# First feed-forward norm: factor multiplied behind the up projection on GpSimd, operand halves made during the output projection

## The edit

The reciprocal root `rinv` no longer multiplies the operand of the up projection. The halves `h_hi` and `h_lo` are made of `x` times the gain, each block as soon as the output projection has updated it, between the other work of ScalarE and VectorE there; `xn` and the whole-f32 first pair go. `rinv` is multiplied into each pair's up sum (`us`, 128 x 388) on GpSimd, and `mid` waits for that. TensorE's sum of squares stands behind the first seven blocks of the first two up units, and the order of the splits and of the loop over pairs is changed on ScalarE and VectorE.

```diff
-WHOLE_PAIRS = (0,)
-WHOLE = ([U_UP0 + 2 * i + k for i in WHOLE_PAIRS for k in range(2)] + [U_UP1 + GT * i + GT - 1 for i in range(2, NG)]
+WHOLE = ([U_UP1 + GT * i + GT - 1 for i in range(2, NG)]
          + list(range(U_DN1, U_END)))
...
-        OUT0_SPLITS = {0: (U_S, U_S + 1), 2: (U_S + 2,), 4: (U_S + 3,)}
-        BEFORE_NORM1 = range(U_UP0, U_UP0 + 2)
-        AFTER_NORM1 = range(U_UP0 + 2, U_UP0 + AHEAD)
+        OUT0_SPLITS = {0: (U_S, U_S + 1), 1: (U_S + 2,), 2: (U_S + 3,)}
+        UP0_EARLY = {3: U_UP0 + 0, 4: U_UP0 + 1, 6: U_UP0 + 2}
+        UP0_LATER = range(U_UP0 + len(UP0_EARLY), U_UP0 + AHEAD)
...
@@ GpSimd @@
+            for i in range(FC):
+                pool.wait_ge(rinv_ready, 2)
+                pool.wait_ge(u_summed, i + 1)
+                two = us[i % 2][:, :, :]
+                g.tensor_tensor(two, two, rinv[:, 0:WIN0].unsqueeze(1).broadcast_to([P, 2, WIN0]), ALU.mult).then_inc(u_scaled, 1)
...
@@ ScalarE @@
             for c in range(KC):
                 act.wait_ge(x_updated, c + 1)
+                gained_hi(1, c)
                 square_block(1, c, x[:, c, NORM_X[1]])
-            for u in BEFORE_NORM1:
+                if c in UP0_EARLY:
+                    hi(UP0_EARLY[c])
+            for u in UP0_LATER[0:2]:
                 hi(u)
             roots(1)
-            for c in range(KC):
-                act.wait_ge(xn_ready, c + 1)
-                s.activation(h_hi[:, c, :], xn[:, c, :], ACT.Copy).then_inc(hi_ready, 1)
             s.activation(warm[:, :], eps_col[:, :], ACT.Gelu_apprx_tanh)
-            for u in AFTER_NORM1:
+            for u in UP0_LATER[2:3]:
                 hi(u)
...
             def mid(i):
 
-                act.wait_ge(u_summed, i + 1)
+                act.wait_ge(u_scaled, i + 1)
...
+            up_low(0)
+            for u in UP0_LATER[3:]:
+                hi(u)
             for i in range(FC):
                 hi(U_UP0 + 2 * i + AHEAD)
-                up_low(i)
                 if i:
+                    up_low(i)
                     gelu(i - 1)
                 hi(U_UP0 + 2 * i + AHEAD + 1)
-                mid(i)
                 if i:
                     y_hi_part(i - 1)
+                mid(i)
...
@@ VectorE @@
                 x_add(c, c % 4, U_OUT0 + c + 1, slice(0, WIN0))
+                h_lo_part(1, c)
                 if c >= 2:
                     add_square(1, c - 1)
+                if c - 1 in UP0_EARLY:
+                    lo(UP0_EARLY[c - 1])
             add_square(1, KC - 1)
-            for u in BEFORE_NORM1:
+            for u in UP0_LATER[0:2]:
                 lo(u)
             inverses(1)
-            dve.wait_ge(rinv_ready, 2)
-
-            def norm1_lo(c):
-                dve.wait_ge(hi_ready, KC + c + 1)
-                v.tensor_tensor(h_lo[:, c, :], xn[:, c, :], h_hi[:, c, :].bitcast(F32), ALU.subtract).then_inc(lo_ready, 1)
-
-            for c in range(KC):
-                v.scalar_tensor_tensor(xn[:, c, :], x[:, c, :], gain_at(1, c), rinv[:, 0:WIN0], ALU.mult,
-                                       ALU.mult).then_inc(xn_ready, 1)
-                if c:
-                    norm1_lo(c - 1)
-            norm1_lo(KC - 1)
-            for u in AFTER_NORM1:
+            for u in UP0_LATER[2:3]:
                 lo(u)
...
+            up_sum(0)
+            for u in UP0_LATER[3:]:
+                lo(u)
             for i in range(FC):
+                if i:
+                    up_sum(i)
+                    product(i - 1)
                 lo(U_UP0 + 2 * i + AHEAD)
-                up_sum(i)
-                lo(U_UP0 + 2 * i + AHEAD + 1)
-                if i:
-                    product(i - 1)
-                conv(i)
                 if i:
                     y_lo_part(i - 1)
+                conv(i)
+                lo(U_UP0 + 2 * i + AHEAD + 1)
...
@@ TensorE @@
-            for m in range(UP):
-                u = U_UP0 + m
-                if m == 0:
-                    sum_squares(1)
-                if m >= 4:
-                    pe.wait_ge(u_summed, m // 2 - 1)
-                if u in WHOLE:
...
+            def up0_blocks(m, blocks):
+                if blocks[0] == 0:
+                    if m >= 4:
+                        pe.wait_ge(u_summed, m // 2 - 1)
+                    pe.wait_ge(w_lo_ready, splits_to(U_UP0 + m))
+                for c in blocks:
+                    if m < 2:
+                        pe.wait_ge(lo_ready, KC + c + 1)
+                    ins = both(m % 4, w_parts(U_UP0 + m, c), h_parts[:, c, :, :], c == 0, c == KC - 1)
+                if blocks[-1] == KC - 1:
                     ins.then_inc(unit_done, 1)
...
+            for m in range(2):
+                up0_blocks(m, range(7))
+            sum_squares(1)
+            for m in range(2):
+                up0_blocks(m, range(7, KC))
+            for m in range(2, UP):
+                up0_blocks(m, range(KC))
```

More of the change, by code:

```diff
@@ L263, in trunk @@
         f0 = ExitStack()
-        xn = sb("xn", [P, KC, WIN0], F32, f0)
         u_lo = [sb(f"u_lo{k}", [P, 2, WIN0], F32, f0) for k in range(2)]
@@ L353, in trunk @@
         consts = sem("consts")
-        xn_ready = sem("xn_ready")
+        u_scaled = sem("u_scaled")
         hi_ready = sem("hi_ready")
@@ L773, in up_low @@
                 act.wait_ge(unit_done, U_UP0 + 2 * i + 2)
-                if i in WHOLE_PAIRS:
-                    if i:
[L777 to L781, removed]
                 if i >= 2:
@@ L1075, in _ @@
                 x_add(c, c % 4, U_OUT0 + c + 1, slice(0, WIN0))
+                h_lo_part(1, c)
                 if c >= 2:
                     add_square(1, c - 1)
+                if c - 1 in UP0_EARLY:
+                    lo(UP0_EARLY[c - 1])
             add_square(1, KC - 1)
-            for u in BEFORE_NORM1:
+            for u in UP0_LATER[0:2]:
                 lo(u)
             inverses(1)
-            dve.wait_ge(rinv_ready, 2)
-            def norm1_lo(c):
-                dve.wait_ge(hi_ready, KC + c + 1)
-                v.tensor_tensor(h_lo[:, c, :], xn[:, c, :], h_hi[:, c, :].bitcast(F32), ALU.subtract).then_inc(lo_ready, 1)
-            for c in range(KC):
-                v.scalar_tensor_tensor(xn[:, c, :], x[:, c, :], gain_at(1, c), rinv[:, 0:WIN0], ALU.mult,
-                                       ALU.mult).then_inc(xn_ready, 1)
-                if c:
-                    norm1_lo(c - 1)
-            norm1_lo(KC - 1)
-            for u in AFTER_NORM1:
+            for u in UP0_LATER[2:3]:
                 lo(u)
             def up_sum(i):
-                if i in WHOLE_PAIRS:
-                    return
-                dve.wait_ge(u_half, sum(k not in WHOLE_PAIRS for k in range(i + 1)))
+                dve.wait_ge(u_half, i + 1)
                 if i:
@@ L1477, in _ @@
                 out0(c, order).then_inc(unit_done, 1)
-            for m in range(UP):
-                u = U_UP0 + m
-                if m == 0:
-                    sum_squares(1)
-                if m >= 4:
-                    pe.wait_ge(u_summed, m // 2 - 1)
-                if u in WHOLE:
[L1487 to L1491, removed]
-                    ins.then_inc(unit_done, 1)
[L1493 to L1499, removed]
+            def up0_blocks(m, blocks):
[8 more added lines that the diff above has]
+                if blocks[-1] == KC - 1:
+                    ins.then_inc(unit_done, 1)
+            for m in range(2):
[5 more added lines that the diff above has]
+                up0_blocks(m, range(KC))
             for c in range(KC):
```

## What the kernel has to compute

```python
def rms_norm(x, g):
    y = x * lax.rsqrt(jnp.mean(x * x, axis=-1, keepdims=True) + EPS)
    return y * g

def conv_ffn(h, w_up, conv_w, conv_b, w_down):       # w_up: 1024 x 5632
    T = h.shape[1]
    u = h @ w_up
    up = jnp.pad(u, ((0, 0), (CONV_WIDTH - 1, 0), (0, 0)))
    c = conv_b + sum(up[:, i:i + T] * conv_w[i] for i in range(CONV_WIDTH))
    g, val = jnp.split(c, 2, axis=-1)
    return (jax.nn.gelu(g) * val) @ w_down

x = x + mixer(rms_norm(x, norm_mix[0]))              # ends in the output projection
x = x + conv_ffn(rms_norm(x, norm_ffn[0]), ...)
```

## Baseline

| | |
|---|---|
| time, median of 3 runs | 507.29 us (505.52 to 509.82) |
| profiled execution: its time | 510.06 us |
| profiled execution: span of the slowest core | 508.3 us |
| spans of the 8 cores | 497.5 to 508.3 us |
| PE busy | 475.6 us, 94% |
| DVE busy | 347.3 us, 68% |
| ACT busy | 323.3 us, 64% |
| POOL busy | 16.7 us, 3% |
| DMA | 101.73 MB, mean 200 GB/s |
| chain that ended last | PE 76%, DVE 11%, ACT 5%, SPq 3%, issue 3%, DMA 2% |

### Its profile

One profiled execution on the slowest core, in us unless ns is written; L12 is line 12 of the kernel. 1 busy time (PEld: TensorE's weight loads), 2 busy tenths in 40 slices (PEclk: granted clock), 3 DMA queues, 4 the chain that ended last, 5 costly groups with the idle time before them and its releaser, 6 DMA issues.

```text
span 508.3 us, 7666 instructions; the slowest of 8 cores (497.5 to 508.3 us)
## 1 busy us (share of the span) xinstructions
PE 475.6 (94%) x2847; PEld 384.5 (76%) x2847; DVE 347.3 (68%) x617; ACT 323.3 (64%) x539; POOL 16.7 (3%) x38
## 2 busy tenths in 40 slices
PE   6979999999989896999999999999998799999994
PEld 5864778888768796989999999999777455555431
DVE  3854381212672885899999998877796479988312
ACT  5846761523267871878888887656686599887322
POOL 3002030000010100000000000000000000000000
PEclk7996859999999999799999999999998899999998
DMA  7994022322330169999855565799997384899950
GB/s 205 307 320 158 1 83 62 105 84 84 88 99 23 43 177 324 324 307 347 289 169 163 147 173 163 220 323 334 316 328 241 116 270 144 273 318 340 335 183 21
DMA packets 31143, 101.73 MB, mean 200 GB/s; under 512 B 3505, under 2 KB 4674, under 8 KB 31106
## 3 DMA queue, kind: packets, MB, share of 16 engines
q1 hardware_dynamic: 30738, 100.37, 62.1%
q10 hardware_dynamic: 368, 0.87, 0.6%
HBM read 100.96 MB, written 0.26 MB: 199 GB/s over the span
## 4 chain that ended last, share of the span: by engine, by line
PE 76%; DVE 11%; ACT 5%; SPq 3%; issue 3%; DMA 2%; DVEq 0%; ACTq 0%
PE ps L1286 21%; PE ps L1279 10%; PE ps L1288 10%; PE ps L1280 10%; PE ps L1281 10%; PE ps L1666 4%; DVE w_lo L949 3%; PE ps L1521 3%; DMA w_raw<-w_mix 2%; ACT w_hi L650 2%; DVE sbA L1017 2%; PE ps L1362 2%; SPq L576 1%; PE ps L1363 1%; DVE rinv L965 1%
## 5 line engine op out<-in xcount | busy, mean ns | idle before, releaser
L949 DVE TENSOR_TENSOR w_lo<-w_raw,w_hi 128x1024 fp32r<-128x1024 f32 (+2 forms) x161 | 181.2, 1152 | 70.1 <-ACT w_hi L650 69.9
L650 ACT ACTIVATE w_hi<-w_raw 128x1024 fp32r<-128x1024 f32 (+2 forms) x161 | 156.5, 997 | 58.1 <-PE ps L1281 45.8
L1286 PE MATMUL ps<-h_parts,w_hi 128*128 128x388 f32 x336 | 98.7, 364 | 1.2 <-DVE us L1106 1.2
L1288 PE MATMUL ps<-h_parts,w_lo 128*128 128x194 f32 x336 | 85.2, 254 | 0.0
L1286 PEld LDWEIGHTS ps<-h_parts,w_hi 128*128 128x128 f32 x336 | 63.4, 189 | 1.8 <-DVE us L1106 1.4
L1288 PEld LDWEIGHTS ps<-h_parts,w_lo 128*128 128x128 f32 x336 | 64.3, 191 | 0.0
L1286 PE MATMUL ps<-y,w_hi 128*128 128x384 f32 x176 | 50.5, 361 | 0.0
L1288 PE MATMUL ps<-y,w_lo 128*128 128x192 f32 x176 | 44.0, 250 | 0.0
L1279 PE MATMUL ps<-h_hi,w_hi 128*128 128x194 f32 (+1 forms) x112 | 38.7, 345 | 4.2 <-DVE w_lo L945 2.1
L1279 PE MATMUL ps<-w_hi,h_parts 128*66 128x512 f32 (+1 forms) x102 | 42.4, 416 | 0.0
L1280 PE MATMUL ps<-w_lo,h_parts 128*66 128x512 f32 (+1 forms) x102 | 39.2, 384 | 0.0
(11 more groups left out here) (244 smaller groups left out, 788.0 us busy)
## 6 DMA issues: line engine op xcount, KB each, us to landing
w_raw<-w_up SPq DMA_DIRECT2D x88, 512.0 KB, 8.5
w_raw<-w_mix SPq DMA_DIRECT2D x52, 512.0 KB, 8.0
w_raw<-w_down SPq DMA_DIRECT2D x22, 512.0 KB, 9.2
w_raw<-w_down SPq DMA_DIRECT2D x16, 384.0 KB, 3.7
w_raw<-w_down SPq DMA_DIRECT2D x16, 320.0 KB, 3.0
xv<-xT SPq DMA_DIRECT2D x8, 256.0 KB, 8.0
x<-xT SPq DMA_DIRECT2D x1, 776.0 KB, 16.8
bias_sb<-bias ACTq DMA_DIRECT2D x1, 576.0 KB, 9.7
```

The lines of the kernel that those rows point to most:

```text
L650: s.activation(w_hi[split_slot(u)][:, 0:cols], w_raw[raw_slot(u)][:, 0:cols], ACT.Copy).then_inc(w_hi_ready, 1)
L949: v.tensor_tensor(w_lo[split_slot(u)][:, 0:cols], w_raw[raw_slot(u)][:, 0:cols], w_hi[split_slot(u)][:, 0:cols].bitcast(F32), ALU.subtract ...
L1286: mm(ps[:, bank, 0:2 * n], w[0], hi_lo.rearrange("p a t -> p (a t)"), start=first, stop=False, skip_group_check=True)
L1288: return mm(ps[:, bank, 0:n], w[1], hi_lo[:, 0, :], start=False, stop=last, skip_group_check=True)
```

## Timing with the edit

Run time went up by 6.8%.

The kernel takes 541.11 us (median of 4 runs) where the kernel before took 506.40 us (median of 4 runs, 503.19 to 509.82; it was 507.29 us for the three of them known ahead of the prediction). Some executions run one die at a lower granted clock, as one of the four here (558.60 us, clock 0.85 to 0.89), and from here on times and ratios are those of the other runs, 540.96 us for this kernel (540.68 to 541.25). It is slower by a ratio of 1.068, 95% interval 1.062 to 1.074, some 34.6 us.

A forecast was written before the change was run, and what follows sets the result against it. It took TensorE and VectorE as both full in the up stage, with GpSimd's step stalling each pair: 25 us lost, less 8 us gained, plus some 1.5 us for the first pair, slack taken off, +17 us: 524 us, range 499 to 531.

The forecast's parts named there:

- eighteen up sums gate TensorE, 18 x 1.4 = 25 us: Up stage: GpSimd's step between up sum and convolution loses about 1.4 us per pair, 25 us over eighteen up sums.
- the second up sum ends near 214, some 8 us earlier: Start of the up stage: with the norm off the path, up units start at 198.5 us, gaining some 8 us.
- the first pair's own loss: First pair of up units: it pays for the GpSimd step too, some 1.5 us with a little slack taken off.
- the 499 us: Whole kernel: end time were GpSimd free, its multiplication not held up by VectorE and hidden behind product and next split.
- until VectorE itself waits: Up stage: GpSimd stands still until VectorE waits for the convolution's input, about 1.4 us lost per pair.
- some 1.5 us of slack: Sum of the terms: a little slack, its size not given there, taken off to reach +17 us.

## Review

### Why the prediction was wrong

**The measured cause.** The change costs some 34.6 us (540.96 against 506.40 us) because of the multiplication that it puts on GpSimd, between each pair's up sum and its convolution. With that multiplication left out the kernel took 505.84 us. GpSimd and VectorE get in each other's way in SBUF: the multiplication takes 0.95 us beside a VectorE split that has one operand in PSUM, and 2.33 us beside the same split with both in SBUF. With that one operand moved to PSUM the kernel took 513.20 us. So 1.4 us of each 2.33 us is standing still, VectorE then waits 1.42 us for the result, and as VectorE had no slack (busy 75.00 of 75 us before), the period of a pair went from 4.60 to 6.20 us.

The Trainium skill, page "SBUF — State Buffer", section "Who interferes with whom", says that VectorE and GpSimd share one pair of SBUF ports as an exclusive lock, and that a VectorE instruction with two SBUF inputs contends with a GpSimd instruction that reads SBUF, while one with at most one such input, outside the faster two-port modes, does not. The runs agree: 2.33 against 0.95 us, by the place of one operand. Of the instruction's own length the Trainium skill, page "GPSIMD Engine Reference", section "Elementwise — side-by-side cycle accounting", gives some 2.6 cycles for an element, by which 388 elements at 1.2 GHz would be an estimate of 0.84 us. The 0.95 us measured beside the split that reads PSUM is 0.11 us above that.

**Direction and main mechanism held, the sizes failed.** The prediction read from two GpSimd selects in the mixer (0.54 us alone, 2.54 us beside two VectorE subtractions) that GpSimd would stand still and that each pair would pay between up sum and convolution. It forecast 524 us and up to 531 us; the time lay 10 us above that. Two terms of its sum were mis-sized, a third was left at nothing, and its rule for when GpSimd gets its turn was wrong.

**The loss in the loop over pairs: "eighteen up sums gate TensorE, 18 x 1.4 = 25 us".** Measured 32.1 us. The loss per pair was 1.6 us: beside VectorE's wait of 1.42 us the convolution took longer (1.52 us in place of 1.40 us for its four steps). And twenty periods count, from the second up sum to the last, since the down projection needs every pair's `y`: 20 x 1.6 = 32 us.

**The gain of the earlier start: "the second up sum ends near 214, some 8 us earlier".** Measured 2.6 us earlier with the multiplication, 3.4 us without it; the prediction had 6.5 us left after the first pair's own loss. It said that it followed all three queues, but VectorE's queue fell behind already in the output projection. Before, the last block of `x` was updated 0.8 us after TensorE's last matmul of the projection (which ended at 198.51 us):

```profile
198.94 0.36 DVE L976 TENSOR_TENSOR x<-ps,x 128x194 f32<-128x194 f32 x1
```

After the change it was updated 5.7 us after that matmul (which ended at 195.63 us). Each block now brings a low half, with a wait of 0.53 us for ScalarE's high half ahead of it, and two of the up splits stand between the updates:

```profile
193.95 0.42 DVE L980 SCALAR_TENSOR_TENSOR h_parts<-x,par,h_parts 128x194 fp32r<-128x194 f32 x1 [0.53 <-ACT h_parts L666]
...
200.98 0.36 DVE L975 TENSOR_TENSOR x<-ps,x 128x194 f32<-128x194 f32 x1
```

TensorE waited 2.48 us for such a half. With the multiplication left out, moving the low halves behind the other work of their block brought the second up sum 2.5 to 2.8 us earlier. So the 499 us that the prediction gave for a GpSimd that costs nothing weren't there: with the multiplication left out it was 505.84 us.

**No term for the end of the stage.** The prediction put nothing at the start of the down projection, which starts late and slow, 4.1 us in sum. TensorE waits for the last pairs' `y`, which now have GpSimd's step ahead of them; these are its waits between 180 and 400 us in the kernel after (us in total, times, longest):

```profile
PE ps L1277 <- DVE us L1094: 23.7, 18, 1.9
PE ps L1277 <- DVE y L1116: 5.9, 2, 4.2
PE ps L1277 <- DVE h_parts L980: 2.5, 1, 2.5
```

Before the change TensorE had no wait for `y` there. After that hole (TensorE busy 4.22 of 10 us) the granted clock in the next 10 us was 0.69, part of the time at the lower of its two levels, and the residual updates of the down projection took 2.2 us longer from first to last. Before, and with the multiplication left out, the granted clock was 1.00 in every window of 10 us from the end of the loop to the last of these updates; how the 2.2 us divide between the clock and the waits is not shown.

**GpSimd stands still "until VectorE itself waits".** The amount fits, the rule doesn't, and that it fits is luck: the instruction behind which GpSimd was let in, the split of `y`, is also VectorE's last one ahead of its wait. With the product going to a tile that nobody reads, VectorE never waited, and GpSimd was done after the same 2.3 us; VectorE was then held 0.70 us a pair, and the kernel took 520.99 us. So 15.2 us of the 35.1 us are paid even if nobody waits for the result. The trace of the kernel before had shown it: taken one by one, the two selects of 2.54 us ended at 67.47 and 68.70 us, each just behind the end of one VectorE subtraction (67.33 and 68.55 us), and VectorE went on without a pause, with the second subtraction and then with a scan:

```profile
66.16 1.31 POOL L625 TENSOR_SCALAR_AFFINE_SELECT sbG<-sbG 128x128 f32<-128x128 f32 x1 [5.78 <-ACT sbG L710]
...
67.24 1.31 DVE L949 TENSOR_TENSOR w_lo<-w_raw,w_hi 128x1024 fp32r<-128x1024 f32 x1
67.43 1.27 POOL L625 TENSOR_SCALAR_AFFINE_SELECT sbG<-sbG 128x128 f32<-128x128 f32 x1
...
68.47 2.10 DVE L1017 TENSOR_TENSOR_SCAN sbA<-sbA,sbR 128x896 f32<-128x896 f32 x1
```

Added up, the measured terms are -2.6 + 32.1 + 4.1 = 33.6 us. The prediction's were -8 + 1.5 + 25 = 18.5 us, of which it took off some 1.5 us of slack, to 17 us; no run shows that slack.

### What to carry to other kernels

An idle GpSimd isn't free help for a VectorE that runs without a pause on operands in SBUF: here a multiplication of 0.95 us cost 1.6 us a pair on the path, and 0.7 us a pair off it. Before giving it work, look in the trace for a GpSimd instruction beside VectorE and one alone, and at which of VectorE's instructions have an operand in PSUM. And when work is moved forward under another stage, follow the queue of the engine that has to do it there, not only that of the engine it frees.

### What the hardware showed beside that

Which boundary lets GpSimd in is not the same everywhere. In the steady loop its instruction starts 0.12 us before the end of VectorE's product, and it is passed by at that end and at the end of the split of 1.21 us behind it; it then runs behind the 0.34 us instruction that follows. In the first pair it starts 0.23 us into a split and is let in at that split's end; the two splits behind take 3.10 us together, where two took 2.35 us earlier in the same timeline:

```profile
203.88 2.35 DVE L948 TENSOR_TENSOR w_lo<-w_raw,w_hi 128x1024 fp32r<-128x1024 f32 x2
...
209.52 1.21 DVE L948 TENSOR_TENSOR w_lo<-w_raw,w_hi 128x1024 fp32r<-128x1024 f32 x1
...
209.75 1.79 POOL L630 TENSOR_TENSOR us<-us,rinv 128x388 f32<-128x388 f32 x1 [40.64 <-DVE us L1094]
...
210.65 3.10 DVE L948 TENSOR_TENSOR w_lo<-w_raw,w_hi 128x1024 fp32r<-128x1024 f32 x2
```

No run tells the two cases apart, and what decides between them stays open.
